# Attention stages of a four-block transformer kernel: the TensorE work of two slots joined into one pair

## The diff under test

In all stages but `diff`, the work of two slots is joined. The even slot has the scores and the projection steps of both slots. The odd slot t then has the transpositions of tiles t - 3 and t - 2 and after them the values of the pair t - 5, t - 4. So the transposition of an odd tile and the values of a pair come one slot sooner than before, and the projection steps of the odd slot stand ahead of what the even slot had behind its own. The work of the other engines and its order stay as they are.

```diff
-                    for part in parts[max(sum(slots[:t]), begun):sum(slots[:t + 1])]:
-                        part()
...
-                    tt = t - T_BEHIND
-                    if 0 <= tt < 32:
-                        if tt < 2:
-                            pe.wait_ge(v_copied, 4 * b["v"] - 1 + tt)
-                        pe.wait_ge(p_scaled, b["ps"] + tt + 1)
-                        pe.wait_ge(pt_copied, u + tt + 1)
-                        transposed(tt, span(tt), maps4).then_inc(pt_ready, 1)
-                    tv = t - V_BEHIND
+                    if t % 2 == 0:
+                        for part in parts[max(sum(slots[:t]), begun):sum(slots[:t + 2])]:
+                            part()
+                        continue
+                    for tt in (t - T_BEHIND, t - T_BEHIND + 1):
+                        if 0 <= tt < 32:
+                            if tt < 2:
+                                pe.wait_ge(v_copied, 4 * b["v"] - 1 + tt)
+                            pe.wait_ge(p_scaled, b["ps"] + tt + 1)
+                            pe.wait_ge(pt_copied, u + tt + 1)
+                            transposed(tt, span(tt), maps4).then_inc(pt_ready, 1)
+                    tv = t - V_BEHIND + 1
                     if 0 <= tv < 32:
-                        g, head = tv // 8, tv % 2
-                        if head:
-                            if tv == 1:
+                        g = tv // 8
+                        if tv % 8 == 1:
+                            if tv == 1:
                                 pe.wait_ge(y_split, 2 * b["g"] + 1)
-                            if tv % 8 == 1:
-                                pe.wait_ge(o_taken, u + 8 * max(g - 1, 0) + 2)
-                            pe.wait_ge(pt_copied, u + tv + 3)
-                            weighted_pair(OB[g % 2], tv // 2, span(tv), lambda head, k: values(g, 64 * head, k))
+                            pe.wait_ge(o_taken, u + 8 * max(g - 1, 0) + 2)
+                        pe.wait_ge(pt_copied, u + tv + 3)
+                        weighted_pair(OB[g % 2], tv // 2, span(tv), lambda head, k: values(g, 64 * head, k))
```

More of the change, by code:

```diff
@@ L748, in attention @@
                         q_turn(axial_turn(b, t // 8 + 1))
-                    for part in parts[max(sum(slots[:t]), begun):sum(slots[:t + 1])]:
-                        part()
                     if kind == "diff":
+                        for part in parts[max(sum(slots[:t]), begun):sum(slots[:t + 1])]:
+                            part()
                         if t % 2 == 0 and 0 <= t - 4 < 32:
```

## The program it belongs to

```python
q, k, v = split(h @ w_in)                       # 512 tokens, 8 heads of 64
s = einsum('bhqd,bhkd->bhqk', q, k) * scale + bias
p = softmax(where(mask, s, NEG), axis=-1)
o = einsum('bhqk,bhkd->bhqd', p, v)
```

## Baseline

| | |
|---|---|
| median of 3 runs | 3023.19 us |
| the profiled execution | 3022.8 us, span 3021.0 us |
| PE busy | 2975.2 us (98%) |
| DVE / ACT / POOL busy | 1449.0 / 774.2 / 1659.4 us |
| chain that ended last | PE 94%, DVE 3%, issue 1% |
| projection matmul 128x512 (L519, PA) | 391 ns mean of one, 1152 of them |
| transpositions (L646) | 392 + 320 of 276 and 279 ns, 115.3 us busy |
| weighted values (L781) | 94.4 us busy in 1344 matmuls |
| granted TensorE clock | 0.997 |

### One profiled run, no edit

The page is one execution under the profiler, slowest core; times in us unless marked ns, Lnnn a source line. Parts: engine busy times, 40 slices in busy tenths (PEclk is TensorE's granted clock), DMA queues, the critical chain, the costliest instruction groups (busy, mean ns, idle before and its releaser), DMA issues.

```text
span 3021.0 us, 41775 instructions
## 1 busy us (share of the span) xinstructions
PE 2975.2 (98%) x14292; PEld 2347.9 (78%) x14292; DVE 1449.0 (48%) x2511; ACT 774.2 (26%) x1419; POOL 1659.4 (55%) x1254
## 2 busy tenths in 40 slices
PE   8999999999999999999999999999999999999999
PEld 6767888887688888777688878888767788778887
DVE  4455444225544442365543476640575544576621
ACT  3343222113432210163411132210262411122200
POOL 4434666664156666533266656667423366556674
PEclk9999999999999999999999999999999999999999
DMA  6352223323122233213222222233114222222232
GB/s 159 103 165 79 97 96 106 104 84 93 34 84 94 95 106 107 90 50 80 68 85 103 84 77 97 94 107 104 64 39 103 65 94 94 84 84 96 94 108 90
DMA packets 99737, 276.53 MB, mean 92 GB/s; under 512 B 38014, under 2 KB 38782, under 8 KB 99634
## 3 DMA queue, kind: packets, MB, share of 16 engines
q1 hardware_dynamic: 97184, 269.03, 27.4%
q10 hardware_dynamic: 2450, 6.13, 1.0%
HBM read 271.39 MB, written 11.54 MB: 94 GB/s over the span
## 4 chain that ended last, share of the span: by engine, by line
PE 94%; DVE 3%; issue 1%; ACT 0%; POOL 0%; DMA 0%; ACTq 0%; DVEq 0%; POOLq 0%
PE PA L518 13%; PE PA L520 12%; PE PA L519 12%; PE PB L518 10%; PE PB L520 10%; PE PB L519 10%; PE S L733 3%; PE O L781 3%; PE T L646 3%; PE O L518 3%; PE O L519 3%; PE O L520 3%; PE O L550 1%; PE S L634 1%; PE S L636 1%
## 5 line engine op out<-in xcount | busy, mean ns | idle before, releaser
L476 POOL TENSOR_TENSOR wl<-raw,wh 128x1024 fp32r<-128x1024 f32 (+3 forms) x410 | 1110.8, 2709 | 32.9
L473 POOL TENSOR_TENSOR zero<-zero 128x1 f32<-128x1 f32 x410 | 82.3, 201 | 1287.5 <-PE PA L520 533.2
L518 PE MATMUL PA<-hh,wh 128*128 128x512 f32 x1152 | 471.3, 409 | 9.0 <-DVE hl L1576 9.0
L474 POOL CAST wh<-raw 128x1024 fp32r<-128x1024 f32 (+3 forms) x410 | 470.2, 1147 | 0.0
L520 PE MATMUL PA<-hh,wl 128*128 128x512 f32 x1152 | 450.9, 391 | 0.0
L519 PE MATMUL PA<-hl,wh 128*128 128x512 f32 x1152 | 450.8, 391 | 0.0
L518 PEld LDWEIGHTS PA<-hh,wh 128*128 128x128 f32 x1152 | 217.2, 189 | 101.4 <-issue 52.8
L518 PE MATMUL PB<-hh,wh 128*128 128x512 f32 x720 | 287.4, 399 | 1.2 <-DVE tmps L1996 1.2
L520 PE MATMUL PB<-hh,wl 128*128 128x512 f32 x720 | 280.9, 390 | 0.0
L519 PE MATMUL PB<-hl,wh 128*128 128x512 f32 x720 | 280.6, 390 | 0.0
L519 PEld LDWEIGHTS PA<-hl,wh 128*128 128x128 f32 x1152 | 217.6, 189 | 46.8 <-issue 5.1
(11 more groups left out here) (389 smaller groups left out, 5411.7 us busy)
## 6 DMA issues: line engine op xcount, KB each, us to landing
raw<-in_w_up SPq DMA_DIRECT2D x176, 512.0 KB, 3.2
raw<-in_w_down SPq DMA_DIRECT2D x64, 768.0 KB, 4.3
raw<-in_w_merge SPq DMA_DIRECT2D x48, 768.0 KB, 4.3
raw<-in_w_out SPq DMA_DIRECT2D x30, 512.0 KB, 3.2
strips_na<-in_rpb SPq DMA_DIRECT2D x1, 7620.0 KB, 31.4
raw<-in_w_pool SPq DMA_DIRECT2D x12, 512.0 KB, 3.2
raw<-in_w_na_qk SPq DMA_DIRECT2D x12, 512.0 KB, 3.3
raw<-in_w_na_v SPq DMA_DIRECT2D x8, 512.0 KB, 3.2
```

The source lines that it names most:

```text
L473: nc.gpsimd.tensor_tensor(zero[:, :], zero[:, :], zero[:, :], ALU.add)
L474: nc.gpsimd.tensor_copy(wh[s][:, 0:width], raw[s][:, 0:width]).then_inc(w_head, 1)
L476: nc.gpsimd.tensor_tensor(wl[s][:, 0:width], raw[s][:, 0:width], wh[s][:, 0:width].bitcast(F), ALU.subtract).then_inc(w_split, 1)
L518: mm(dst, h_, rh, start=first, stop=False)
```

## A guess before measuring

The prediction took TensorE, busy for 98% of the span, to bound the kernel: 3023 us less 16 saved in turns plus 28 of new waits gave 3035 us, with 3031 put as likeliest, range 3012 to 3045 us.

## On the chip

Run time went up by 2.1%.

The changed kernel takes 3087.32 us (3085.22 to 3088.97, 4 runs) against 3022.95 us: a ratio of 1.021, 95% interval 1.0194 to 1.0226. That is 64 us slower. It lies on the side that was forecast but far outside the range of 3012 to 3045 us.

What follows compares the result with a forecast made beforehand.

Steps and rivals of the forecast that it cites:

- saves about 16 us in turns: Pairs of slots: TensorE turns less often between kinds of work, 0.2 us in some 64 pairs, about 0.1 in 32.
- The odd transposition waits for its bank: Pairs without projection steps: transposition reached at 1.65 us, bank copied out by 3.26 us, so TensorE waits 1.6 us.
- the weighted values would not wait for their copies: Values of a pair: no risk of a wait, as their copies are still two slots old.
- These waits sum to 28 us: Added bank waits: 8 us in 12 axial pairs, 17 in 14 others, 3 in pairs with one or two steps.
- cut the wait from 1.6 to 0.7 us: Axial pairs without projection steps: about 0.85 us was already waited on VectorE, so some 0.7 us each is new.
- I took 4 us off my own sum: Whole kernel: likeliest time 3031 us instead of 3035, as ScalarE may have run ahead elsewhere.
- The strongest other way: Bank waits mostly hidden, only 8 us showing: 3015 us; faster by over 0.2% was given chance 0.25.

## Review

### Why the prediction was right in direction and wrong in size

The main cause of the 64 us: the change brings the transposition of each odd tile one slot forward, to where its PSUM bank is not yet free, because ScalarE copies that bank only behind the next pair's first exp. TensorE's waits for transpositions went from 0.7 to 58.7 us, and its clock was at the lower level for 48 us more in the same stages. With ScalarE's two copies moved ahead of that exp, and nothing else changed, the kernel took 3008.84 us instead of 3087.32, 13 us less than the 3022.31 us of the kernel before.

- *TensorE bounds the stages, and the change saves about 16 us in turns.* Right in sum: in the run with the copies moved, the six attention stages were 13.3 us shorter than before with 4.1 us more gaps (time in which TensorE ran no matmul) and the same 10.2 us at the lower clock, so about 17 us.
- *The odd transposition waits for its bank, by 1.6 us where there are no projection steps.* Right as a mechanism, and in size where nothing but the chain of score, exp and copy stands ahead: 1.52 us in the causal stage. That the weighted values would not wait for their copies was right too: the changed kernel has no such wait in these stages.
- *These waits sum to 28 us.* This term was mis-sized; the gaps in the stages grew by 54 us (60.3 - 6.4), by 20 in the axial stages, where I had 8, and by 34 in the others, where I had 20. I took one pair's chain for all and discounted the axial stages. In the neighbourhood stages the next score stood behind VectorE's scaling of a pair's maps, which takes 0.88 us alone and 3.05 to 4.05 us beside GpSimd's subtraction, so that the waits were 3.2, 3.2 and 4.7 us in slots 6 and 7 of the three groups. In the axial stages I had cut the wait from 1.6 to 0.7 us for every pair without projection steps. In slots 6 and 7 it was 2.1 to 2.6 us: the bare chain of 1.6 to 1.7 us, which no other wait covered, and 0.4 to 0.9 us that two table loads of ScalarE put ahead of the exp. In slots 4 and 5 it was at most 0.8 us. The new dependency put everything that stands ahead of the copy, on three engines, on TensorE's path.
- *Nothing was said of the clock.* This was the missing term, put at nothing without a reason. After the waits TensorE's granted clock fell to the lower level: 69.0 us against 18.3. With one wait in each of the first three groups of the causal, dilated and neighbourhood stages filled by matmuls that nobody reads, 39 us of that went and the kernel took 15.5 us less, 0.40 us for each. For the 51 us more at the lower clock this makes 20 us. The sum is then 54 + 20 - 17 = 57 us of the 64. Where the other 7 us went is not shown; if they are the clock's too, it cost 27 us. The comparison with the run with the copies moved, which has the same matmuls in the same order, points the same way: there TensorE's matmuls ran for 25.6 us less in the six stages, with 47.8 us less at the lower clock. The Trainium skill puts the penalty at the throttled time times (1 - K/N), with K/N the share of the clock that is granted, here one half ("TensorE: Matmul & The Clock Gate", section "Terms"). By that rule the estimate is 25 us, which lies within the 20 to 27 us of the runs.
- *I took 4 us off my own sum* (3031 instead of 3035), since the wait had been read from one place. One place was indeed too little, but most of the time came from places that were worse, not better.
- *The strongest other way, that the waits are mostly hidden and the time is 3015 us,* did not come about: waits for VectorE that the axial stages had before did not cover the new ones; the two axial stages grew by 12.0 and 11.7 us.

What stays open: how the saved 17 us divide among the entries into projection and the joined transpositions. Joining the projection steps alone was meant to show it, but the kernel took 3051.6 us for a reason of its own: with the odd transposition behind six steps, the score that reuses its map waited, and TensorE in turn.

### What to carry to other kernels

When one engine's work is moved forward, look at who frees each buffer that it writes, and at what stands ahead of that release in the other engine's program order: here the copy was ready to run and stood behind an exp that belonged to the next pair. Move the releasing instruction along with its user. Price a new wait on TensorE at more than its length, since the lower clock that followed many of them here cost some 0.4 us for each microsecond at it, and read the chain behind it at its worst place in each stage, not at one place.

### What the runs showed of the hardware that was not expected

- The lower clock followed even on waits of 1.52 us: in the causal stage one ended at 69.89 us and the clock was at the lower level from 71.6 to 75.0 us, with TensorE at work all through it. It did not always follow: the causal and dilated stages have six waits of 1.52 us, and a stretch at the lower level began within 2 us of the end of three of them.
- Matmuls whose result nobody reads, set into waits of 3.2 and 4.7 us, made the kernel faster (a neighbourhood stage 105.0 us instead of 110.0), as they kept the clock up.
- A scaling of 128x512 on VectorE in place, 0.44 us of its own, did not end while GpSimd's 3.48 us subtraction ran: two of them took 4.05 us instead of 0.88. The changed kernel's trace has 24 such scalings that began while GpSimd subtracted, and each ended 0.28 to 0.39 us after the subtraction did.
